# Bias table read from shifted rows in SBUF, and the edge mask added by 64-row matmuls

### What is the reference?

```python
h = rmsnorm(x, pre_norm_g)
proj = einsum('bsd,de->bse', h, w_in)               # 1024 -> 2304
q, k, v, g_a, u_p, g_p = split(proj)                # 512, 128, 128, 512, 512, 512
# attention: 8 query heads of 64 on 2 key heads, blocks of 128 queries on 384 keys
s = q k^T / 8
rel = key - query;  bias = rel_bias[t5_bucket(rel)] # a table of 32 buckets x 8 heads
valid = |rel| <= 128 and 0 <= key_pos < S
s = where(valid, s + bias, -1e30)
m = max(max(s), sink);  p = exp(s - m)
p = p / (sum(p) + exp(sink - m));  a = (p v) * silu(g_a)
# pooling: centred mean over windows 2, 4, 8, 16 minus the token, linear map, scale
y = multiscale_pool(u_p) * silu(g_p)
x + rmsnorm([a; y] @ w_out, post_norm_g)
```

### What does the change do?

The scratch in HBM is gone. `tab` is 416 columns wide and is filled with -1e30 as a whole; ACT copies the table's 257 columns in four pieces of 32 partitions, each piece 32 columns further left than the one before. The eight bias loads read from `tab` in SBUF: head h from partitions h, 32 + h, 64 + h and 96 + h, 32 overlapping rows of 384 entries from each. They wait for ACT's four copies in place of the scratch's DMA, and what overwrites `tab` later (ACT at the first u, DVE at uh) waits for the eight loads. The edge mask is 128 partitions high, ones but for rows 0 and 64 (entries that are one give a term of zero); its matmuls take 64 rows each, half 0 for head c and half 1 for head 4 + c, and both follow the pair's two score matmuls. The mask is loaded from a [128, 2, 128] input.

```diff
-TAB_COPY = 8 * 512 + 128
+TAB_ROW = 4 * (SEG_TOK + 16)
...
-_held = {0: (-1, ("act_tab", 1)), ...
+_held = {0: (-1, ("act_tab", 4)), ...
...
-    tab_scr = nc.dram_tensor("tab_scr", [16, TAB_COPY], F32, kind="Internal").ap()
...
-    ones1 = sb("ones1", [1, 128], BF16)
-    mneg = sb("mneg", [1, 2, 128], BF16)
-    mrow1 = sb("mrow1", [1, 2, 128], F32)
+    ones1 = sb("ones1", [128, 128], BF16)
+    mneg = sb("mneg", [128, 2, 128], BF16)
+    mrow1 = sb("mrow1", [128, 2, 128], F32)
...
-    tab = upf[:, 512:1024]
+    tab = upf[:, 512:928]
...
         def load_bias(h):
-            sp.dma_start(out=B[:, h, h // 4:h // 4 + 384], in_=bass.AP(tab_scr.tensor, h * 512, [[TAB_COPY + 8, 16], [1, 8], [1, 384]])).then_inc(sig[f"hank{h % 4 // 2}"], 16)
+            sp.dma_start(out=B[:, h, h // 4:h // 4 + 384], in_=bass.AP(tab.tensor, tab.offset + h * TAB_ROW, [[32 * TAB_ROW, 4], [1, 32], [1, 384]])
+                         ).then_inc(sig[f"hank{h % 4 // 2}"], 16)
...
                 if tok == ("xs", 2):
-                    sp.wait_ge(sig["scr"], 16)
+                    sp.wait_ge(sig["act_tab"], 4)
                     for h in (0, 4, 1, 5):
                         load_bias(h)
...
+                edge = {0: 0, 15: 1}.get(b)
                 for g in range(2):
                     if n > 1:
                         pe.wait_ge(sig["dve_sc"], 2 * (n - 2) + g + 1)
-                    edge = {0: 0, 15: 1}.get(b)
                     m = pe.matmul(sS[:, g, 1 - g:385 - g], lhsT=qT[s % 2][64 * g:64 * g + 64, c, (b % 4) * 128:(b % 4 + 1) * 128],
                                   rhs=kT[64 * g:64 * g + 64, b * 128:b * 128 + 384], start=True, stop=(edge is None))
-                    if edge is not None:
-                        m = pe.matmul(sS[:, g, 1 - g + 256 * edge:129 - g + 256 * edge], lhsT=ones1[:, :], rhs=mneg[:, edge, :], start=False, stop=True)
-                    m.then_inc(sig["pe_group"], 1)
+                    if edge is None:
+                        m.then_inc(sig["pe_group"], 1)
+                if edge is not None:
+                    for g in range(2):
+                        pe.matmul(sS[:, g, 1 - g + 256 * edge:129 - g + 256 * edge], lhsT=ones1[64 * g:64 * g + 64, :], rhs=mneg[64 * g:64 * g + 64, edge, :],
+                                  start=False, stop=True).then_inc(sig["pe_group"], 1)
...
-        act.dma_start(out=mrow1[:], in_=bass.AP(kmask_row_d.tensor, 0, [[0, 1], [EXT - 128, 2], [1, 128]])).then_inc(sig["ld_sink"], 16)
+        act.dma_start(out=mrow1[:], in_=kmask_ends_d[:, :, :]).then_inc(sig["ld_sink"], 16)
...
                 if e == 3:
+                    act.wait_ge(sig["pool_tab"], 1)
                     act.wait_ge(sig["pe_group"], 1)
-                    act.copy(out=tab[:, 127:384], in_=ring[:, 0, 127:384]).then_inc(sig["act_tab"], 1)
-                    act.wait_ge(sig["pool_tab"], 2)
-                    act.wait_ge(sig["act_tab"], 1)
-                    act.dma_start(out=bass.AP(tab_scr.tensor, 0, [[TAB_COPY, 16], [512, 8], [1, 512]]), in_=tab).then_inc(sig["scr"], 16)
+                    for i in range(4):
+                        act.copy(out=tab[32 * i:32 * i + 32, 127 - 32 * i:384 - 32 * i], in_=ring[32 * i:32 * i + 32, 0, 127:384]).then_inc(sig["act_tab"], 1)
...
                 if s == 0 and c == 0:
-                    act.wait_ge(sig["scr"], 16)
+                    act.wait_ge(sig["hank0"], 64)
+                    act.wait_ge(sig["hank1"], 64)
...
-        pool.memset(tab[:, 0:127], NEG).then_inc(sig["pool_tab"], 1)
-        pool.memset(tab[:, 384:512], NEG).then_inc(sig["pool_tab"], 1)
+        pool.memset(tab, NEG).then_inc(sig["pool_tab"], 1)
...
-        m["kmask_row"] = np.ascontiguousarray(km)
+        ends = np.ones((128, 2, 128), np.float32)
+        ends[[0, 64], 0] = km[:128]
+        ends[[0, 64], 1] = km[EXT - 128:]
+        m["kmask_ends"] = ends
```

More of the change, by code:

```diff
@@ L194 @@
 BANK, BANK_FREE = {}, {}
-_held = {0: (-1, ("act_tab", 1)), 1: (-5, None), 2: (-4, None), 3: (-3, None), 4: (-2, None)}
+_held = {0: (-1, ("act_tab", 4)), 1: (-5, None), 2: (-4, None), 3: (-3, None), 4: (-2, None)}
 for at_ in ORDER:
@@ L285, in ht_pieces @@
     return out
-SEMS = """ld_e ld_gpre ld_sink ld_small ld_late ld_post scr hank0 hank1 os0 os1 pe_group
+SEMS = """ld_e ld_gpre ld_sink ld_small ld_late ld_post hank0 hank1 os0 os1 pe_group
 act_warm act_tab act_sq act_cast act_k act_v act_q act_u act_tanh act_exp act_sqo
@@ L302, in build_nc @@
     x_ext = din("x_ext", [EXT, D])
-    kmask_row_d = din("kmask_row", [EXT])
     gpre_d = din("gpre", [128, 8])
     w_in_d = din("w_in", [D, D_IN])
+    kmask_ends_d = din("kmask_ends", [128, 2, 128])
     relb_d = din("rel_bias_x16", [32, 128])
@@ L772, in dve_program @@
             elif kind == "uh":
-                dve.wait_ge(sig["scr"], 16)
+                dve.wait_ge(sig["hank0"], 64)
+                dve.wait_ge(sig["hank1"], 64)
                 dve.wait_ge(sig["pe_group"], GROUP[tok])
```

### Where does the old version spend its time?

How to read it: one execution, slowest core, us unless ns; L and a number is a source line. 1 busy time by engine, 2 the same in 40 slices (tenths; PEclk the granted TensorE clock), 3 DMA queues, 4 the chain that set the end, 5 groups by cost and what they waited for, 6 DMA issues and landing times.

```text
span 283.5 us, 7436 instructions; the slowest of 8 cores (278.8 to 283.5 us)
## 1 busy us (share of the span) xinstructions
PE 252.6 (89%) x1972; PEld 137.3 (48%) x2002; DVE 182.8 (64%) x450; ACT 175.9 (62%) x453; POOL 147.4 (52%) x202
## 2 busy tenths in 40 slices
PE   0577869999999999999999999999989899999960
PEld 0354533644465444456566755755434354445530
DVE  0270552574788578776765568877783778786763
ACT  3546744788755577767677486856665567766410
POOL 2442334259856588384367376333367447036472
PEclk9999975999999999999999999999999999999998
DMA  6999999819971959668947977476923496963133
GB/s 192 289 297 326 228 254 344 288 46 285 253 266 30 266 117 262 151 127 228 249 68 185 212 144 196 99 173 101 236 59 66 67 320 121 199 188 105 74 149 149
DMA packets 55131, 52.50 MB, mean 185 GB/s; under 512 B 40434, under 2 KB 43028, under 8 KB 55092
## 3 DMA queue, kind: packets, MB, share of 16 engines
q1 hardware_dynamic: 54272, 51.65, 72.2%
q10 hardware_dynamic: 820, 0.38, 0.6%
HBM read 33.93 MB, written 8.65 MB: 150 GB/s over the span
## 4 chain that ended last, share of the span: by engine, by line
PE 74%; issue 6%; DMA 5%; DVE 4%; SPq 4%; POOL 3%; ACT 2%; DVEq 0%; POOLq 0%; ACTq 0%
PE ring L570 34%; PE ring L654 18%; PE sS L598 6%; DMA sb_slots<-x_ext 5%; PE ob L621 4%; SPq L419 2%; PE ring L537 2%; PE ring L608 2%; PE ring L526 2%; PE ring L546 2%; SPq L428 2%; PE ring L629 1%; PE ring L639 1%; DVE sb_os L843 1%; ACT sb_junk L675 1%
## 5 line engine op out<-in xcount | busy, mean ns | idle before, releaser
L570 PE MATMUL ring<-sb_hT,sb_Win_b 128*128 128x512 bf16 (+4 forms) x597 | 114.3, 340 | 1.1 <-DVE sb_nm L794 0.3
L731 ACT ACTIVATE sb_P<-sb_sc,sb_nm 128x385 bf16<-128x385 f32 x128 | 77.9, 610 | 43.8 <-DVE sb_nm L794 38.3
L794 DVE CUSTOM_DVE_ANT_0 sb_sc<-sS,sb_B 128x385 f32<-128x385 f32 x128 | 66.6, 555 | 26.9 <-PE sS L598 21.4
L570 PEld LDWEIGHTS ring<-sb_hT,sb_Win_b 128*128 128x128 bf16 x608 | 52.9, 99 | 47.8 <-issue 6.7
L654 PE MATMUL ring<-sb_Wout_b,sb_G 128*128 128x512 bf16 x242 | 57.5, 379 | 3.0 <-issue 1.0
L975 POOL TENSOR_TENSOR sb_os<-sb_os,sb_slots 128x1024 f32<-128x1024 f32 (+1 forms) x16 | 35.5, 2221 | 14.1 <-DVE sb_os L843 14.1
L654 PEld LDWEIGHTS ring<-sb_Wout_b,sb_G 128*128 128x128 bf16 x256 | 23.5, 98 | 27.3 <-issue 3.0
L878 POOL TENSOR_SCALAR sb_r<-sb_ms 128x1 f32<-128x1 f32 x16 | 4.8, 300 | 50.7 <-ACT sb_junk L737 50.5
L942 POOL TENSOR_TENSOR sb_ta<-sb_upT 128x527 f32<-128x527 f32 x16 | 17.0, 1063 | 23.4 <-ACT sb_upT L718 14.2
L737 ACT ACTIVATE sb_junk<-ring 128x512 bf16<-128x512 f32 x32 | 18.8, 588 | 14.0 <-PE ring L654 12.7
L843 DVE SCALAR_TENSOR_TENSOR sb_os<-ring,sb_rstd,sb_gpost 128x512 f32<-128x512 f32 x32 | 22.5, 744 | 6.7 <-POOL sb_rstd L880 4.7
(11 more groups left out here) (86 smaller groups left out, 308.2 us busy)
## 6 DMA issues: line engine op xcount, KB each, us to landing
sb_slots<-x_ext SPq DMA_DIRECT2D x34, 512.0 KB, 5.6
y<-sb_os SPq DMA_DIRECT2D x14, 512.0 KB, 5.6
sb_slots<-w_in SPq DMA_DIRECT2D x8, 512.0 KB, 11.5
sb_slots<-w_out SPq DMA_DIRECT2D x8, 512.0 KB, 5.7
sb_Wout_b<-w_in SPq DMA_DIRECT2D x4, 512.0 KB, 15.0
sb_G<-w_in SPq DMA_DIRECT2D x4, 512.0 KB, 11.4
sb_B<-tab_scr SPq DMA_DIRECT2D x8, 192.0 KB, 11.1
sb_os<-w_in SPq DMA_DIRECT2D x2, 512.0 KB, 11.2
```

Source lines behind the costliest of these rows:

```text
L570: m = pe.matmul(bank(tok)[:, off:off + m_], lhsT=Win_b[:, dk, wcol:wcol + 128], rhs=hT[:, dk, col:col + m_], start=(dk == 0), stop=(dk == 7))
L731: act.activation(out=P[:, (n - 1) % 3, 31 + 385 * g:416 + 385 * g], in_=sc[:, g, :], func=AF.Exp, bias=nm[:, g:g + 1], scale=-1.0, accum_o ...
L794: dve.tensor_tensor_reduce(out=sc[:, g, :], in0=sS[:, g, 0:385], in1=B[:, 4 * g + c, ::-1], scale=-1.0, scalar=3e38, op0=ALU.add, op1=ALU. ...
```

### What were the times without the change?

| | |
|---|---|
| median of 3 runs | 284.5 us (284.38 to 286.68) |
| profiled execution, its time | 284.56 us |
| profiled execution, span of the slowest core | 283.5 us (cores 278.8 to 283.5) |
| mean granted clock of the cores | 0.977 to 0.996 |
| PE busy | 252.6 us, 89% of the span |
| DVE, ACT, POOL busy | 182.8, 175.9, 147.4 us |
| chain that ended last | PE 74%, issue 6%, DMA 5%, DVE 4%, SP's queue 4% |
| DMA | 52.50 MB, 185 GB/s mean |

### What was predicted before the run?

The DMA stream was taken to bound the start from 20 us, and PE, 97% busy from 40 us, the end. 8 us of stalls less 3.8 us from the masks was given as +4.5 us: 289 us, range 280 to 299.

### Did it help?

The edit cost 2.1% of the run time.

The changed kernel took 292.23 us against 285.31 us, medians of all runs side by side; the ratio is 1.0209, with a 95% interval of 1.012 to 1.0298. By the medians it is 6.9 us slower, by the ratio 6.0 us (3.4 to 8.5). The profiled execution took 292.08 us, its slowest core had a span of 291.0 us. One of its executions, at 309.55 us, was disturbed on one die and is left out of the ratio.

A forecast was written before the change was run, and what follows sets the result against it.

The forecast's parts named there:

- The stream is the limit of the start: Start of the kernel: from 20 us the DMA stream is the limit, share 1.01 to 1.03, free only after 50 us.
- PE is 97% busy from 40 us on: From 40 us to the end: PE is 97% busy and sets the end of the kernel.
- Little from the wait that vanishes: SP's bias-load issue: its 6.2 us wait for the scratch goes, but gives little as the queue is full behind it.
- The 0.5 us for less data: DMA stream: 0.25 MB less written and 0.13 MB more mask read, put at 0.5 us.
- 19 us for the loads, 14 us more: Eight bias loads, 1.5 MB: if a quarter of engines or read paths serves them, 19 us where 4.9 at today's rate.
- Read paths: Bias loads from four partitions: perhaps only a quarter of the read paths serves them, by SBUF ports, at 20 GB/s each.
- 8 us of stalls: Behind the late bias loads: x tile 9, later bias loads and u blocks wait; 8 us of stalls expected.
- about 8 us slack: Start, before masked scores and the first u product: about 8 us of delay can be absorbed.
- 3.8 us from the masks: Edge pairs of blocks 0 and 15: quicker masks save 0.48 us for each of 8 pairs, nearly all on the chain.
- The total: Whole kernel: +4.5 us, 289 us; slower by over 1% had a chance of 0.50, within 1% 0.20.
- The strongest way to the other side: Bias loads: few-partition reads keep the old rate and 3.8 us stay whole, 280.7 us; faster by over 1%: 0.30.

### Why was the prediction right in direction and mechanism, and which terms were mis-sized?

**The main cause.** The slowdown comes from one thing: the eight bias loads read through an access pattern whose outermost dimension is 4 instead of 16, and are then served by about four of the 16 DMA engines, while all other loads stand in the queue behind them. Of their packets at most six were in flight at a time, where it was up to 17. The DMA share fell from 1.02 and 1.03 to 0.43 and 0.40 in the two stretches from 30 to 50 us. With the pattern alone put back to 16 the changed kernel took 283.11 us instead of 292.23 (ratio to the kernel before 0.9894 instead of 1.0209). With the source left in HBM and only the pattern set to 4, the kernel before went to 290.0 us (1.0173). The Trainium skill's page "DMA: Bandwidth & Descriptors", section "Why a DMA increments its semaphore by 16 and not by 1", states that the number of engines is the largest up to 16 that divides the slowest dimension (of size over 1) of both sides; by that rule, four here and 16 before. The trace agrees: in the changed kernel the number of packets in flight that is met most often between 30 and 50 us is 4, before it is 16. The bias loads' 79.0 us of packet time need 19.8 us on four engines, and they took 24.3 us from the first packet to the last, other loads in between, where before they took 13.7 us.

**The stream is the limit of the start.** The prediction said that the DMA stream bounds the kernel from 20 to 50 us, so that all behind the bias loads waits for them. This held. The first of the u weight blocks was issued 10.8 us later, ACT waited 6.5 us for a weight block, DVE 5.6 us for the second four bias loads, and score pairs started 7.2 us later from 66 us on; 5.9 us of that was still there at block 15's last pair. It also said that PE is 97% busy from 40 us on. That is so up to 270 us (224.7 of 230 us); to the end of the span it is 94% (228.9 of 243.5 us).

**Little from the wait that vanishes.** The prediction gave SP's wait of 6.2 us for the scratch no gain, as the queue is full behind it. This held: the first bias load was issued 5.2 us earlier, but its first packet moved at 30.1 us, where it had been 28.0. The 0.5 us for less data is in no sum; 0.12 MB at 324 GB/s is 0.4 us.

**19 us for the loads, 14 us more.** Forecast as 1.5 MB over four engines at 20 GB/s each. It was given as an "if", for engines or for read paths. The packets bear out both figures: 1536 bytes in 77 ns are 19.9 GB/s, and 79.0 us of packet time over four engines are 19.8 us. The last packet landed 12.7 us later than before (54.3 us for 41.7), near the 14. Which of the two it is was left open. The runs settle it for the changed kernel: it is the engines, as the same pattern on HBM puts the same limit on the packets in flight and brings the DMA share down to the same 0.43.

**Read paths.** The doubt that few partitions are slow to read is not what happened in the changed kernel, where the packets were faster (77 ns) than those from HBM with 16 engines (120 ns). Something of the kind showed in another kernel: with each load split over one source partition at a time and all engines on it, it took 293.24 us, and from 40 to 50 us its DMA share was 0.76 while only 52 GB/s were moved. The Trainium skill, "SBUF — State Buffer", section "Door 1: The DMA port swizzle", gives a tile on four partitions of one port 27.6 GB/s, and puts partitions 32 apart on one port. A read over two ports would by that come to 55 GB/s, an estimate. The trace does not bear this out as a limit on reads: in the changed kernel each load read four partitions on two such ports, and the first 512 packets took 10.7 us, 73 GB/s. Why the split loads were slow stays open.

**8 us of stalls.** This number has no working. The prediction's own figures, 14 us later with about 8 us slack, leave 6 us, and 8 less the 3.8 of the masks is 4.2 and not the 4.5 that was added. The way of reckoning was right: the last bias packet landed 12.7 us later, it had been 7.8 us ahead of its use (41.7 and 49.5 us), and the third pair of scores was evicted 5.7 us late. The queue behind it adds to that, and at the second pair of block 1 the delay was 7.2 us on the slowest core and 5.8 us on the median one. So 8 came near by luck as much as by reasoning. The lower clock that follows PE's waits is not an added cost on the slowest cores: there the mean granted clock from 30 to 70 us is 0.87 in both kernels, low from 40 to 50 us before (0.56) and for parts of 40 to 70 us in the changed kernel (0.84, 0.84 and 0.81). On the other cores it is 0.91 to 1.00 before and 0.87 to 0.96 in the changed kernel; what that costs no run separates.

**3.8 us from the masks.** This is the term that was mis-sized. The saving in a pair was there, even a little more of it: 0.33 us instead of 0.85. Taken as "nearly all on the path", it was not. The masks alone gave 2.1 us (283.06 us, ratio 0.9927, 0.9885 to 0.997). The three intervals between block 15's pairs shrank by 0.92 us for 1.56 us saved, and after the last score pair 1.5 us were given back on the slowest core, where the clock fell to its lower level. In the changed kernel no gain of the masks can be told from nothing: with the old masks in it, it took 292.11 us, ratio 1.0229 (1.0172 to 1.0285).

**The total.** The sum came to +4.5 us (289 us) where +6.9 us (292.2 us) was measured, inside the range. It is 2.4 us short, and the masks' term alone is too large by 1.7 us or more. The direction was forecast, but not firmly: slower had a chance of 0.50.

**The strongest way to the other side** was that reads from few partitions are as fast as the old ones and leave a gain. The packets were in fact no slower, yet the kernel lost, as only four engines carried them. With the pattern of 16, still out of SBUF, the gain is there: 283.11 us.

### What carries over to other kernels?

Look at the outermost dimension of every DMA's access pattern, on both sides: a load that uses a quarter of the engines blocks the whole queue behind it, and it shows as a DMA share that falls while the issuing engine's own issues get long (here up to 9.95 us). Taking a round trip through HBM away is worth little where the queue is full: the quick masks alone gained 2.1 us, and with the loads out of SBUF by the pattern of 16 it was 3.0 us, a difference that the intervals don't separate. A saving on the busiest engine counts only where that engine isn't about to wait.

### What was not expected of the hardware?

Loads that read one SBUF partition each, with up to 17 packets in flight, were slower than loads that read four partitions with about four in flight: packets of 1536 bytes took 230 ns in the mean, one in ten over 682 ns, against 77 ns. And the same packets were quicker with fewer in flight whatever the source: 75 ns from HBM and 77 ns from SBUF with the pattern of 4, against 108 to 120 ns from HBM and 105 to 106 ns from SBUF with the pattern of 16.
